# Right-hand sums of the output projection made in scratch by accumulating DMA during the input projection, left-hand sums made from the ring of merged rows

## The edit

In every second step of the second half of the input projection SyncE copies a block of `w_out` within device memory into free scratch, and one step later GpSimd's queue adds a second block to it with an accumulating DMA. That is 16 right sums V1 to V4, in all combinations of the inner and column halves, with the minus signs moved to the left sums and to the adding of results on VectorE. The output projection loads one ready block for each of its 56 products into a ring of four, where before it loaded four blocks for each unit. The left sums are made by GpSimd during the merge, directly from pairs of tiles in the `m_out` ring, and stored to scratch; the merge is cut into chunks of 512 and 576 rows instead of 384 and 704.

```diff
+        V_BLOCKS = 16
+        V_STEPS_AT = [*range(PAIRS + 3, PAIRS + 35, 2)]
+        assert len(V_STEPS_AT) == V_BLOCKS and V_STEPS_AT[-1] < STEPS - 1
+
+        def w_block(h, g, name):
+
+            rows = ins["w_out"][0][h * (D // 2):(h + 1) * (D // 2)].rearrange("(j two p) n -> two j p n", two=2, p=P)
+            c0 = g * (D // 2) + (name[1] == "2") * 4 * P
+            return rows[int(name[0]) - 1][:, :, c0:c0 + 4 * P]
+
+        def flat_blocks(tile, start, n):
+            size = 16 * P * P
+            flat = tile.rearrange("a b c -> (a b c)") if len(tile.shape) == 3 else tile.rearrange("a b -> (a b)")
+            return [flat[start + i * size:start + (i + 1) * size].rearrange("(j p n) -> j p n", j=4, p=P) for i in range(n)]
+
+        V_HOMES = [scr["merged"][0:4, :, 5 * P - SMP:9 * P - SMP], scr["merged"][4:8, :, 5 * P - SMP:9 * P - SMP],
+                   *flat_blocks(scr["proj"][0:2], 0, 1), *flat_blocks(scr["pages"], 0, 2), *flat_blocks(scr["resid"], 64 * D, 8),
+                   *flat_blocks(scr["score"], 0, 3)]
+        V_ORDER = [(h, g, name) for h in range(2) for g in range(2) for name in ("V1", "V3", "V2", "V4")]
+        v_block = lambda h, g, name: V_HOMES[V_ORDER.index((h, g, name))]
+        V_PARTS = []
+        for h, g, name in V_ORDER:
+            start, more = {"V1": ("11", "12"), "V3": ("22", "12"), "V2": ("22", "V1"), "V4": ("21", "V2")}[name]
+            V_PARTS.append([v_block(h, g, x) if x[0] == "V" else w_block(h, g, x) for x in (name, start, more)])
...
-        COLS = ((0, 3 * P), (3 * P, TOK))
-        PIECES = (((0, 3 * P),), ((0, 3 * P), (3 * P, 5 * P + SMP)))
+        COLS = ((0, 4 * P), (4 * P, TOK))
+        PIECES = (((0, 4 * P),), ((0, 2 * P + SMP // 2), (2 * P + SMP // 2, 4 * P + SMP)))
...
+        m_out = [at(f"m_out{i}", [P, WN[1]], F32, A0 + off) for i, off in enumerate((169472, 171776, 190464, 192768))]
+        sums = [at(f"sums{i}", [P, 4, 2 * P], F32, A0 + off) for i, off in enumerate((46080, 129536))]
...
+        SLOTS = 4
+        w_raw_at = [at(f"w_ring{i}", [P, 4, NW], F32, A0 + 8192 * i) for i in range(SLOTS)]
...
+        RIGHT = ("V1", "11", "21", "V2", "V3", "22", "V4")
...
+        def load_w(sp, w):
+            s, n = w // 7, w % 7
             _, h, g = of_unit(s)
-            sp.dma_start(W_TILES[x][1][:], w_block(h, g, name)).then_inc(w_in_landed[x], 16)
...
+            src = v_block(h, g, RIGHT[n]) if RIGHT[n][0] == "V" else w_block(h, g, RIGHT[n])
+            sp.dma_start(w_raw_at[w % SLOTS][:], src.rearrange("j p n -> p j n")).then_inc(w_in_landed[w % SLOTS], 16)
...
             if name[0] == "S":
-                sp.wait_ge(sums_stored, SUMS_STORED0 + 16 * 4 * (SUM_TURN.index((q, h)) + 1))
-                sp.dma_start(left_raw[n][:].rearrange("p j n -> p (j n)"), sum_rows[q, h, SUM_OF.index(name)])\
-                    .then_inc(left_landed[n], 16)
+                for par in range(2):
+                    sp.wait_ge(sums_stored[par], SUMS_STORED0 + 16 * 2 * (k + 1))
+                sp.dma_start(left_raw[n][:].rearrange("p j n -> p (j n)"),
+                             scr["proj"][SUM_TILES[q, h] + SUM_OF.index(name)][:, 0:4 * PAIR]).then_inc(left_landed[n], 16)
             else:
-                k0, c0 = HALF_K * h + 4 * (name[2] == "2"), 2 * PAIR * q + PAIR * (name[1] == "2")
-                sp.dma_start(left_raw[n][:], m_rows[k0:k0 + 4, :, c0:c0 + PAIR].rearrange("k p n -> p k n"))\
-                    .then_inc(left_landed[n], 16)
-
-        SUM_TURN = ((0, 0), (1, 0), (0, 1), (1, 1))
+                m_stored_half(sp, q, h)
+                c0 = 2 * PAIR * q + PAIR * (name[1] == "2")
+                rows = m_rows[HALF_K * h:HALF_K * (h + 1), :, c0:c0 + PAIR].rearrange("(j two) p n -> two p j n", two=2)
+                sp.dma_start(left_raw[n][:], rows[int(name[2]) - 1]).then_inc(left_landed[n], 16)
...
-                if n == 26:
+                if n == 8:
+                    sp.wait_ge(gate_moved, GATE_MOVED0 + 32)
+                    load_oz(sp, 1, 2)
+                if n == 18:
                     sp.wait_ge(prod_done, PROD_DONE0 + KT)
-                    for name in ("12", "11", "22"):
-                        load_w(sp, 0, name)
+                    sp.wait_ge(v_added, 16 * V_BLOCKS)
+                if 18 <= n < 18 + 2 * SLOTS and n % 2 == 0:
+                    load_w(sp, (n - 18) // 2)
+                if n in (19, 21, 23):
+                    load_left(sp, 0, (n - 19) // 2)
             for n in (STEP_N - 2, STEP_N - 1):
                 load_gates(n)
-            merged_before(sp, KT + HALF_K - 2)
-            merged_before(sp, KT + HALF_K - 1)
-            for n in (1, 2, 0):
-                load_left(sp, 0, n)
-            sp.wait_ge(prod_done, PROD_DONE0 + steps_done(STEP_N - 1))
-            load_w(sp, 0, "21")
-            for n in range(3, 7):
-                load_left(sp, 0, n)
+            sp.wait_ge(u_lo_set, U_LO_SET0 + STEP_N)
+            load_left(sp, 0, 3)
+            load_left(sp, 0, 4)
+            load_left(sp, 0, 5)
+            sp.wait_ge(u_lo_set, U_LO_SET0 + STEP_N + 1)
+            load_w(sp, SLOTS)
+            sp.wait_ge(m_set, M_SET0 + steps_done(STEP_N - 1))
+            load_left(sp, 0, 6)
+            for par in range(2):
+                sp.wait_ge(sums_stored[par], SUMS_STORED0 + 16 * 8)
...
-            def next_w(s, name, n):
-                if s < UNITS - 1:
-                    sp.wait_ge(u_lo_set, U_LO_SET0 + STEP_N + 7 * s + n + 1)
-                    if name == "12":
-                        sp.wait_ge(w_sum, W_SUM0 + 4 * s + 4)
-                    load_w(sp, s + 1, name)
+            def next_w(s, n):
+                w = 7 * s + n + 1
+                if w + SLOTS < 7 * UNITS:
+                    sp.wait_ge(u_lo_set, U_LO_SET0 + STEP_N + w + 1)
+                    load_w(sp, w + SLOTS)
...
-            def load_sums(x):
-                q, h = SUM_TURN[x // 4]
-                if x % 4 == 0:
-                    last = KT + HALF_K * (h + 1)
-                    merged_before(pool, last - 2)
-                    merged_before(pool, last - 1)
-                need(pool, sums_stored, 16 * x, SUMS_STORED0)
-                for y in range(2):
-                    pool.dma_start(sums[:, y].rearrange("p t n -> p (t n)"),
-                                   m_rows[HALF_K * h + 4 * y + x % 4][:, 2 * PAIR * q:2 * PAIR * (q + 1)]).then_inc(sums_landed, 16)
+                pool.dma_start(m_rows[n % KT][:, a:b], m_out[n % 4][:, 0:b - a]).then_inc(m_stored[n % 2], 16)
 
             def take_sums(x):
-                q, h = SUM_TURN[x // 4]
-                a11, a21, a12, a22 = (sums[:, k, t] for k in range(2) for t in range(2))
-                pool.wait_ge(sums_landed, SUMS_LANDED0 + 32 * (x + 1))
-                for y, (out, one, two, op) in enumerate(((a11, a11, a21, ALU.subtract), (a21, a21, a22, ALU.add),
-                                                         (a22, a22, a11, ALU.subtract), (a12, a12, a22, ALU.subtract))):
-                    need(pool, sums_set, 4 * x + y, SUMS_SET0)
-                    nc.gpsimd.tensor_tensor(out, one, two, op).then_inc(sums_set, 1)
+                q, h, j = x // 8, x // 4 % 2, x % 4
+                left, right = m_out[2 * x % 4], m_out[(2 * x + 1) % 4]
+                a11, a21, a12, a22 = (tile[:, t * PAIR:(t + 1) * PAIR] for tile in (left, right) for t in range(2))
+                s3, s1, s4, s2 = (sums[x % 2][:, y] for y in range(4))
+                if x >= 2:
+                    pool.wait_ge(sums_stored[x % 2], SUMS_STORED0 + 16 * (x // 2))
+                nc.gpsimd.tensor_tensor(s1, a21, a22, ALU.subtract).then_inc(sums_set, 1)
+                nc.gpsimd.tensor_tensor(s3, a11, a21, ALU.subtract).then_inc(sums_set, 1)
+                pool.wait_ge(sums_set, SUMS_SET0 + 4 * x + 1)
+                nc.gpsimd.tensor_tensor(s2, s1, a11, ALU.subtract).then_inc(sums_set, 1)
+                pool.wait_ge(sums_set, SUMS_SET0 + 4 * x + 3)
+                nc.gpsimd.tensor_tensor(s4, a12, s2, ALU.add).then_inc(sums_set, 1)
                 pool.wait_ge(sums_set, SUMS_SET0 + 4 * x + 4)
-                j = x % 4
-                pool.dma_start(sum_rows[q, h][:, :, j * PAIR:(j + 1) * PAIR].rearrange("b p n -> p b n"),
-                               sums[:].rearrange("p k t n -> p (k t) n")).then_inc(sums_stored, 16)
-
-            def weight_sum(s, x):
-                if x == 0:
-                    w_landed_for(pool, s, "11")
-                    w_landed_for(pool, s, "12")
-                    nc.gpsimd.tensor_tensor(w12[:], w12[:], w11[:], ALU.subtract).then_inc(w_sum, 1)
-                if x == 1:
-                    w_landed_for(pool, s, "22")
-                    pool.wait_ge(u_lo_set, U_LO_SET0 + STEP_N + 7 * s + 1)
-                    nc.gpsimd.tensor_tensor(w12[:], w22[:], w12[:], ALU.subtract).then_inc(w_sum, 1)
-                if x == 2:
-                    pool.wait_ge(u_lo_set, U_LO_SET0 + STEP_N + 7 * s + 2)
```

(185 more changed lines are left out.)

54 lines of the change are left out of this document (15 added, 39 removed).

## The computation

```python
def branch_out(o_a, o_b, z_a, z_b, g_a, g_b, w_pa, w_pb, w_out):
    u_a = (o_a * jax.nn.silu(z_a)) @ w_pa
    u_b = (o_b * jax.nn.silu(z_b)) @ w_pb
    return (jax.nn.sigmoid(g_a) * u_a + jax.nn.sigmoid(g_b) * u_b) @ w_out
...
        xp = xp + gate * branch_out(o_a, o_b, z_a, z_b, g_a, g_b, w_pa[l], w_pb[l], w_out[l])
...
    y_prompt = rmsnorm(xp, g_final)
```

## Where the time went without the edit

| | us |
|---|---|
| median of 3 runs (lowest, highest) | 3117.72 (3106.92, 3120.93) |
| the profiled execution | 3117.99 |
| its span | 3116.5 |
| TensorE matmul busy | 2866.6 (92%) |
| VectorE busy | 2007.2 (64%) |
| ScalarE busy | 1088.0 (35%) |
| GpSimd busy | 1400.5 (45%) |
| DMA moved, mean | 582.57 MB, 187 GB/s |

### Its profile

The page is one execution under the profiler, slowest core; times in us unless marked ns, Lnnn a source line. Parts: engine busy times, 40 slices in busy tenths (PEclk is TensorE's granted clock), DMA queues, the critical chain, the costliest instruction groups (busy, mean ns, idle before and its releaser), DMA issues. The chain is left out here.

```text
span 3116.5 us, 56182 instructions
## 1 busy us (share of the span) xinstructions
PE 2866.6 (92%) x21443; PEld 2678.8 (86%) x21443; DVE 2007.2 (64%) x2850; ACT 1088.0 (35%) x1795; POOL 1400.5 (45%) x1233
## 2 busy tenths in 40 slices
PE   5979999999999999999999998999998997668995
PEld 4849999999999999999999997888688996556774
DVE  4587887777776767767775324765456444359777
ACT  5233222332223422333443336644333111234433
POOL 3165566633333455445444433322413024777456
PEclk8999999999999999999999999999998998789997
DMA  9943544445453677778987667634997575445554
GB/s 346 361 132 128 176 157 154 160 153 170 134 159 131 214 165 189 179 170 208 236 228 199 173 180 227 184 114 125 291 317 224 179 227 210 142 145 155 149 172 115
DMA packets 420540, 582.57 MB, mean 187 GB/s; under 512 B 38397, under 2 KB 312509, under 8 KB 418895
## 3 DMA queue, kind: packets, MB, share of 16 engines
q1 hardware_dynamic: 380376, 442.66, 45.1%
q0 software_dynamic: 32800, 112.37, 15.5%
q10 hardware_dynamic: 7200, 25.53, 2.2%
HBM read 413.21 MB, written 168.83 MB: 187 GB/s over the span
## 5 line engine op out<-in xcount | busy, mean ns | idle before, releaser
L3528 PE MATMUL banks<-h_hi,wc_lo 128*128 128x272 f32 x4256 | 1227.9, 289 | 0.0
L3528 PEld LDWEIGHTS banks<-h_hi,wc_lo 128*128 128x128 f32 x4256 | 801.8, 188 | 0.0
L3526 PE MATMUL banks<-h_hi 128*128 128x272 f32 x2432 | 703.8, 289 | 11.9 <-DVE col L3328 9.1
L3527 PE MATMUL banks<-h_lo,h_hi 128*128 128x272 f32 x2432 | 701.9, 289 | 0.0
L3526 PE MATMUL banks<-h_hi,wc_hi 128*128 128x272 f32 x1824 | 526.5, 289 | 1.2 <-DVE mod_t L3399 0.8
L3527 PE MATMUL banks<-h_lo,wc_hi 128*128 128x272 f32 x1824 | 526.3, 289 | 0.0
L3526 PEld LDWEIGHTS banks<-h_hi 128*128 128x128 f32 x2432 | 459.5, 189 | 14.0 <-DVE wc_lo L3311 7.3
L3527 PEld LDWEIGHTS banks<-h_lo,h_hi 128*128 128x128 f32 x2432 | 460.8, 189 | 0.0
L3164 ACT COPY col<-banks 128x544 f32<-128x544 f32 x304 | 186.7, 614 | 652.3 <-PE banks L3528 624.1
L3311 DVE TENSOR_TENSOR wc_lo<-xn_t,h_hi 128x512 fp32r<-128x512 f32 x228 | 188.4, 853 | 279.1 <-ACT h_hi L3141 279.0
L3526 PEld LDWEIGHTS banks<-h_hi,wc_hi 128*128 128x128 f32 x1824 | 343.3, 188 | 4.9 <-issue 4.1
(11 more groups left out here) (360 smaller groups left out, 5799.7 us busy)
## 6 DMA issues: line engine op xcount, KB each, us to landing
raw<-in_w_in SPq DMA_DIRECT2D x76, 1024.0 KB, 6.7
scratch_proj<-col SPq DMA_DIRECT2D x78, 544.0 KB, 3.2
ada_w<-in_w_ada SPq DMA_DIRECT2D x16, 2048.0 KB, 14.0
w<-in_w_out SPq DMA_DIRECT2D x32, 1024.0 KB, 5.6
col<-scratch_proj POOLq DMA_DIRECT2D x44, 544.0 KB, 6.5
scratch_proj<-col ACTq DMA_DIRECT2D x42, 544.0 KB, 4.0
scratch_proj<-col POOLq DMA_DIRECT2D x32, 544.0 KB, 5.8
gate_w<-in_w_ada SPq DMA_DIRECT2D x16, 1024.0 KB, 5.8
```

The source lines that it names most:

```text
L3526: nc.tensor.matmul(dst, hi[:, j, :], high, start=(fresh and j == 0), stop=False, skip_group_check=True)
L3527: nc.tensor.matmul(dst, hi[:, j, :], low, start=False, stop=False, skip_group_check=True)
L3528: mm = nc.tensor.matmul(dst, lo[:, j, :], high, start=False, stop=(j == KB - 1), skip_group_check=True)
```

## Measured

Slower: a run takes 2.6% more time than it did.

The kernel after took 3197.42 us (median; 3190.6 to 3201.82) against 3116.18 us: 1.0262 times as long, 95% interval 1.0231 to 1.0294. It became 81 us slower. The forecast was 3023 us.

What follows compares the result with a forecast made beforehand. The prediction took GpSimd's sums to hold the output projection, with TensorE waiting mostly for low halves of the weights. 3117.7 us - 100 there + 5 for a late load in the input projection = 3023 us, range 2990 to 3062.

Steps and rivals of the forecast that it cites:

- sums on GpSimd held the output projection: Output projection, 2600 to 3063 us: TensorE busy 356.9 of 463 us, other 106 us waits, mostly for weights' low halves.
- low halves take 5.3 us in place of 2.3 when GpSimd works beside VectorE: Output projection: low halves average 3.1 us, single ones 2.3 or 5.3, put down to GpSimd at work beside VectorE.
- The size, 100 us off this stage: Output projection: 463 us becomes 363, from 321 us of products at full clock plus 42 us idle and clock loss.
- The tail unchanged: End of the kernel, after the output projection: the tail of 54 us stays.
- 5 us for the transfers in the input projection: Input projection: 16 copies and 16 accumulating transfers of 1 MB cost 5 us, for a late load.
- The prediction's counter-case: Input projection: accumulating transfers saturate DMA engines, loads 4 us late in 31 steps, 124 us, for 3142 us; slower 0.04.

## Looking back

### Why the prediction was wrong

**The main cause of the outcome.** The change won 125 us in the merge and the output projection and lost 214 us in the input projection. The loss comes from the copies and accumulating transfers of 1 MB between places in device memory. With both cut to single rows the kernel took 2994.25 us, and the projection ended 7 us later than before. Those that read a block of `w_out` use about four of the 16 DMA engines at a time: their 512 packets of 2 KB kept 2.3 to 3.8 in flight on average, and such an accumulation takes some 30 us. Of a load of rotation input made meanwhile a quarter comes late, as fits a load that is spread over all 16 engines: in one place 36 of its 48 landing signals came within 4.9 us and the other 12 after 14.5 to 16.0 us. With the 16 accumulations alone, all reading `w_out`, the projection ended 210 us later than with neither; with 15 of them reading a block that lies in one piece, which kept 10.0 to 14.6 packets in flight and landed in 11 us, 45 us later.

The second half of the projection has a chain with no spare buffer: one buffer of rotation input, loaded when the last rotation is done, and VectorE, in whose order of work the rotations stand ahead of the sums and the low halves that TensorE needs next. From the first issue to the last landing an input took 9.4 us on average in place of 4.7, which over 52 of them is 245 us; VectorE's wait for them went from 1.3 to 241.9 us, and TensorE's wait for VectorE in that stage from 2.8 to 157.6 us. The granted clock fell from 1.00 (2.4 GHz) to a mean of 0.90, as it stood at half, 1.2 GHz, for 3 to 17 us at a time, each time from within a wait of TensorE on. From 1050 us to the end of the projection TensorE idled 173 us in place of 3, and was busy 862 us with the work that took 818 us before: 170 + 44 = 214 us. With the same copies and accumulations in the first half, where no rotation runs, the kernel took 3010.95 us, 0.967 times the kernel before.

**A second, smaller route.** After the last rotation, from about 1870 us, TensorE waited 15.0 us for ScalarE, which waited for its accumulator tiles: these are stored and fetched through the same DMA engines and GpSimd's queue (around one accumulation there the fetches of 544 KB took 16.4 us, the median of three, in place of 6.1). With all 16 transfers reading `w_out` that wait was 36.2 us.

**Step by step.**

- That sums on GpSimd held the output projection: right. With the weight sums and the chain of left sums gone, TensorE's wait for low halves of the weights fell from 79.8 us to 6.3 us.
- That low halves take 5.3 us in place of 2.3 when GpSimd works beside VectorE: the trace agrees, though the times lie all the way between. With GpSimd busy 72 us in place of 299 in the output projection their mean went from 3.10 to 2.61 us. Of the 56, 43 took 2.28 to 2.29 us, 38 of these with nothing on GpSimd, and each of the other 13, of 2.6 to 4.2 us, overlaps an operation of GpSimd. The Trainium skill, "SBUF — State Buffer", section "SBUF: two separate sides", says that an operation of VectorE with two inputs in SBUF and one of GpSimd that reads SBUF take one pair of ports as an exclusive lock, for the whole instruction; that only those that meet an operation of GpSimd took longer fits that.
- The size, 100 us off this stage: right and a little low. First to last product went from 473 to 362 us, at a clock of 0.98 in place of 0.89, and the merge gave 14 us more: 125 us for a forecast of 100.
- The tail unchanged: right, 34 and 32 us from the last product.
- **The step that failed: 5 us for the transfers in the input projection.** It was 214 us. A mean DMA share of 0.78 was read as room for 32 more transfers. But the share never filled (0.75 after), while the transfers of `w_out` blocks held about four engines; what ended the waits was the time from issue to landing of a few loads that had no slack. The prediction's counter-case named the right place, but expected all engines saturated and late weight loads at 4 us for a step, 124 us in all. The loss was 6.9 us for each of 31 steps. The weight loads did come late, 22.0 us from issue to landing in place of 8.3 (medians), but most of them had the slack for it: ScalarE, which splits them first, waited 6.2 us for them in all. The loads that counted were those of the rotations.

**Why moving queues did not help.** The copies alone cost 92 us from SyncE's queue and 82 us from ScalarE's. Behind a copy on SyncE's queue the issues of the rotation loads were slow; with the copies on ScalarE's they were quick, but the loads took longer to land, and from first issue to last landing an input took 7.5 us in the one and 7.1 us in the other. The Trainium skill, "DMA: Bandwidth & Descriptors", section "Queues, rings and completion order", says that the queues are rings on the same 16 engines, and that each engine takes turns between the queues it has work for, a packet at a time. The two runs agree: it mattered little by which queue the copies reached the engines.

**What stays open.** Copies alone (92 us) and accumulations alone (210 us, all of them reading `w_out`) add up to more than the loss of both, 207 us above the run with neither; in the full change half of the accumulations read scratch and land in about 10 us, and waits can overlap. On top of the copies the accumulations added 115 us; what the copies add on top of the full change's accumulations was not measured. Why a block of `w_out` stays on about four engines is not shown either. Its 512 rows lie in four groups of 128 with gaps between the groups, and those of the sources in scratch lie evenly, but no run changed that alone. What the 1536 packets of 8 bytes of an accumulation from `w_out` are is open as well; the copies, with as few packets in flight, had none. A second rotation buffer was not tried, so how much of the loss it would have hidden is open too, as is the share of the first half's lower DMA load in the gain of moving there.

### What to carry to other kernels

Before putting transfers into a stage where TensorE is full, look for loads there whose consumer takes them in order from a single buffer: their slack, not the mean DMA share, is the room that there is. Look at how many DMA engines a large transfer keeps busy, and not only at its size: one on four engines lasts about three times as long as one on all, and can hold up a quarter of a load beside it. Here a source in one piece, or with its rows evenly spaced, spread over nearly all. Work that can be done at any time belongs in the stretch with the fewest such loads: here the same 32 transfers made the projection end 23 us later than before from the first half and 214 us later from the second.

### What the runs showed of the hardware that was not expected

An accumulating transfer of 1 MB within device memory took 28 to 35 us with 3.0 to 3.8 of its 2 KB packets in flight on average, and 9.6 us with 13.5 of the same packets in flight: the spread over the engines made the difference, and not the size of a packet (in the run with 15 of them in 256 packets of 4 KB, 10.0 to 14.6 in flight, they took 10 to 14 us). At the medians of 31 and 11 us that is 34 against 95 GB/s of payload (1.05 MB over each time). The engines' mean busy share did not show the harm: in the stretch from 1100 to 1900 us it was 0.72 with the transfers of 31.9 us and 0.83 with those of 11.0 us. The landing signals of a late load did: 12 of 48 came late. And an issue that takes 5 to 8 us on SyncE, behind a copy, was not what made the load late: with issues of 0.3 us the half-tiles were complete nearly as late (7.1 us on average after the first issue, against 7.5).
